# Encoder layer on eight cores: merge stage by 1024 tokens, scores on half arrays, third projection earlier

## The chip, the cores and the metric

One Trainium2 chip, eight cores, each working on three sequences of its own; nothing is exchanged between cores. The time is that of the device in microseconds, on the slowest of the eight cores. The profile is one execution, read on its slowest core, core 5.

## The reference

One layer of an encoder with two mixing branches. Each core has three sequences of 2048 tokens, width 1024. Weights are f32 in HBM; the kernel computes with bf16 operands.

```python
h = rmsnorm(x, g_mix)
q, k, v, f = split(h @ w_in)                       # 1024 + 1024 + 1024 + 512 columns
q, k = rope(rmsnorm(q, g_q)), rope(rmsnorm(k, g_k))      # 8 heads x 2 maps x 64
# per head: two softmax maps, a = p0 - lam * p1, o = rmsnorm(a @ v, g_sub) * (1 - lambda_init)
attn_out = o @ w_attn_br
four_out = real(fft2(f by groups of 128 channels)) @ w_four_br
gates = sigmoid(h @ w_gate + b_gate)               # 2 x 1024 columns
x = x + (gates[0] * attn_out + gates[1] * four_out) @ w_out
x = x + square(relu(rmsnorm(x, g_mlp) @ w_up)) @ w_down  # 4096 columns
```

## The kernel before, in words

Work is cut into fifteen stages, named in `ORDER`. `A0`, `A1`, `A2` are the projections of the three sequences: norm of 16 token tiles of 128, then two passes (`ps`), each over the 16 tiles with k, q and v of four heads, and at the end the Fourier branch. `C00` to `C21` are attention, sequence and half of its queries: eight heads, eight query tiles of 128 each. `D00` to `D21` are gates, merge, output projection and MLP of the same 1024 tokens.

Within attention a query tile has two maps (`m`) of 64 channels against 2048 keys. Before, the queries of a map lie in a buffer whose other 64 rows are zero, so that each score matmul runs over all 128 rows with the keys of both maps; there are eight of 512 columns for each query tile, in four pairs. Each pair fills two banks of PSUM (3 and 4, or 5 and 6, in turn), and one exponential of 1024 elements on ScalarE reads it (L400) and sums its row. VectorE adds the two row sums, makes the coefficients, scales one map and adds the other (L406, L774 to L783). The result is transposed by DMA (`sb_aT<-sb_p`), except in C00, where TensorE does it (`CPE`), and multiplied with the values: 16 matmuls of 256 columns for two query tiles. Four query tiles are a group. It ends with a norm by a matmul of `sb_oout` and four of `sb_dg`, and with one store of `o`; there are 96 groups, 16 to a C stage.

In a D stage the merge runs over two chunks of 512 tokens (`mix`, called with 0 and 1). For each chunk all gate, attention, Fourier and output weights are loaded from HBM, 20 loads of up to 1 MB for both. The MLP uses each weight for all 1024 tokens. A D stage has 1600 matmuls of 512 columns, an A stage 1024 and the Fourier branch's few others.

The order on each engine is made by a list scheduler at build time (`schedule`). It knows each instruction's estimated duration and its dependencies, and picks, on each engine, the ready one with the lowest pair of priority and place in the program. `PRIO` puts C first on TensorE and last on ScalarE and VectorE. A and D share the buffer `sb_wr`, so a later one of them waits until the earlier releases its part; attention has its own buffers and waits only for data. Each engine then runs its list strictly in order.

The weights of the D stages are cast to bf16 in HBM by DMAs that GpSimd issues (`convert`, L522): 25 casts, `CONV` says how many at which points of C00. GpSimd also issues the seven loads of `w_in` and, for every k and q tile, does one addition of the rotary product (L406).

These lines show what the scheduler sorts by:

```python
def prio(ins):
    return (PRIO.get((ins.eng, ins.tag[:1]), 0), ins.idx)
PRIO = {("pe", "A"): 1, ("pe", "D"): 1, ("act", "C"): 1, ("dve", "C"): 1}
```

## Time and profile before

| | us |
|---|---|
| median of 3 runs | 4359.99 |
| lowest and highest | 4291.34, 4568.88 |
| profiled execution, device time | 4293.87 |
| its span on the slowest core | 4292.0 |
| spans of the eight cores | 4252.4 to 4292.0 |

The profiled execution stands near the lowest of the runs, so its span is set against its own device time, 1.9 us above it. In the profile PE is TensorE, PEld its weight loads, DVE VectorE, ACT ScalarE, POOL GpSimd, SP the engine that issues most DMAs. A busy share is an average over stages that are limited by different things. A matmul's record lasts longer than its place in the pipeline: how many start in a stretch says more than how long each lasts.

### The profile page before, as it was taken

Reading aid. Unit: us, or ns where it says so; the run is one execution under the profiler, and the core shown is the slowest. Engines: PE = TensorE matmul, PEld = TensorE weight load, DVE = VectorE, ACT = ScalarE, POOL = GpSimd, SP = SyncE. Lnnn points to the kernel's source line nnn. Section 1 sums busy time; section 2 is a strip of 40 time slices with the busy share of each in tenths; the row PEclk is TensorE's granted clock in tenths of the full one; section 3 lists DMA queues with packets and bytes.
Section 4 is the critical chain, followed back from the end, with each engine's and each line's share of the span. In section 5 each row is a group of like instructions: output and inputs, shape, how many; then the busy total and the mean of one; then the engine's idle time right before and its main releaser. Section 6 shows DMA issues by size and latency. Waiting matters only on the chain.

```text
span 4292.0 us, 57966 instructions; the slowest of 8 cores (4252.4 to 4292.0 us)
## 1 busy us (share of the span) xinstructions
PE 4005.8 (93%) x20756; PEld 1919.7 (45%) x20756; DVE 2569.4 (60%) x4752; ACT 2636.3 (61%) x5220; POOL 309.7 (7%) x228
## 2 busy tenths in 40 slices
PE   6878878899999999999988899999999999999999
PEld 3434433444444444445433344444544444444444
DVE  6667688767756566766658866676665423522522
ACT  5657765687888877888845677788873311311311
POOL 2321034100000000000014300000000000000000
PEclk9989999999999999999999999999999999999999
DMA  7996898659987799977779889988789426625721
GB/s 162 216 175 130 168 214 206 153 156 218 224 158 161 162 221 261 213 157 173 167 187 227 214 187 210 217 198 167 157 169 267 141 75 229 193 79 184 221 81 69
DMA packets 1060366, 769.30 MB, mean 179 GB/s; under 512 B 851696, under 2 KB 988400, under 8 KB 1027696
## 3 DMA queue, kind: packets, MB, share of 16 engines
q1 hardware_dynamic: 1027312, 732.05, 69.1%
q0 software_dynamic: 32768, 33.56, 5.8%
q8 instruction: 165, 2.70, 0.3%
q14 instruction: 121, 0.99, 0.1%
HBM read 485.50 MB, written 130.02 MB: 143 GB/s over the span
## 4 chain that ended last, share of the span: by engine, by line
PE 76%; DMA 13%; ACT 6%; DVE 3%; issue 2%; SPq 0%; POOL 0%; DVEq 0%; ACTq 0%; POOLq 0%
PE pall L389 75%; DMA sb_aT<-sb_p 6%; DMA sb_wr<-sb_wr 4%; ACT sb_p L400 4%; DVE sb_wr L406 2%; ACT sb_wr L400 2%; DMA sb_wr<-w_in 1%; DMA sb_wr<-x 1%; PE pall L546 1%; DMA sb_wr<-rope 0%; DVE sb_sm L627 0%; DMA sb_wr<-rt 0%; DVE sb_p L406 0%; ACT sb_aT L400 0%; ACT L400 0%
## 5 line engine op out<-in xcount | busy, mean ns | idle before, releaser
L389 PE MATMUL pall<-sb_wr 128*128 128x512 bf16 x12672 | 3016.3, 382 | 134.3 <-DVE sb_wr L406 72.6
L389 PEld LDWEIGHTS pall<-sb_wr 128*128 128x128 bf16 x12672 | 1229.1, 98 | 1639.0 <-DVE sb_wr L406 116.5
L400 ACT ACTIVATE sb_p<-pall 128x1024 bf16<-128x1024 f32 x1536 | 1567.6, 1032 | 419.3 <-PE pall L389 277.7
L389 PE MATMUL pall<-sb_kb,sb_qz 128*128 128x512 bf16 x3072 | 919.1, 386 | 81.1 <-ACT sb_p L400 68.1
L406 DVE TENSOR_TENSOR sb_wr<-pall,sb_wr 128x512 f32<-128x512 f32 (+1 forms) x896 | 599.7, 686 | 501.7 <-PE pall L389 452.5
L400 ACT ACTIVATE sb_wr<-pall 128x512 bf16<-128x512 f32 (+3 forms) x784 | 471.8, 606 | 558.0 <-PE pall L389 525.5
L389 PEld LDWEIGHTS pall<-sb_kb,sb_qz 128*128 128x128 bf16 x3072 | 260.7, 98 | 495.7 <-ACT sb_p L400 342.1
L406 DVE TENSOR_TENSOR sb_p<-sb_p 128x2048 bf16<-128x2048 bf16 x384 | 475.8, 1239 | 8.3
L406 DVE TENSOR_TENSOR sb_wr<-sb_wr 128x512 bf16<-128x512 bf16 (+2 forms) x482 | 228.7, 477 | 353.8 <-ACT sb_wr L400 345.7
L406 POOL TENSOR_TENSOR sb_wr<-sb_wr 128x512 f32<-128x512 f32 x192 | 282.1, 1472 | 1863.0 <-DVE sb_wr L406 1839.5
L389 PE MATMUL pall<-sb_aT,sb_vb 128*128 128x256 bf16 x3072 | 378.3, 278 | 18.4 <-DMA sb_aT<-sb_p 15.7
L389 PEld LDWEIGHTS pall<-sb_aT,sb_vb 128*128 128x128 bf16 x3072 | 304.3, 100 | 100.7 <-DMA sb_aT<-sb_p 22.3
L400 ACT ACTIVATION_READ_ACCUMULATOR sb_p<-pall 128x1 f32 x1536 | 330.2, 215 | 0.0
L779 DVE TENSOR_SCALAR sb_p<-sb_p,sb_sm 128x2048 bf16<-128x2048 bf16 x384 | 290.2, 756 | 10.2
L406 DVE TENSOR_TENSOR sb_sm<-sb_sm 128x2 f32<-128x2 f32 (+1 forms) x385 | 67.0, 174 | 382.1 <-ACT sb_p L400 380.3
L400 ACT ACTIVATE sb_wr<-sb_wr,sb_vecs 128x512 f32<-128x512 f32 x192 | 120.5, 710 | 284.7 <-DVE sb_wr L416 284.5
L400 ACT ACTIVATE sb_wr<-sb_wr 128x1024 bf16<-128x1024 f32 (+1 forms) x108 | 114.0, 1057 | 176.8 <-DMA sb_wr<-sb_wr 66.0
L416 DVE COPY sb_wr<-pall 128x512 f32<-128x512 f32 (+1 forms) x200 | 138.0, 690 | 139.7 <-PE pall L389 119.2
L400 ACT ACTIVATE sb_sm<-sb_sm 128x8 f32<-128x8 f32 (+1 forms) x577 | 139.7, 252 | 125.9 <-DVE sb_sm L627 78.7
L406 DVE TENSOR_TENSOR sb_wr<-sb_wr,sb_sm 128x512 bf16<-128x512 f32 x192 | 142.9, 749 | 68.1 <-DMA sb_wr<-sb_wr 61.9
L627 DVE TENSOR_REDUCE sb_sm<-sb_wr 128x8 f32<-128x512 f32 x192 | 130.2, 678 | 48.0 <-ACT sb_wr L400 47.1
L410 DVE SCALAR_TENSOR_TENSOR sb_wr<-sb_wr,sb_sm 128x1024 bf16<-128x1024 f32 x96 | 125.9, 1315 | 29.5 <-ACT sb_sm L400 29.4
(49 smaller groups left out, 1234.0 us busy)
## 6 DMA issues: line engine op xcount, KB each, us to landing
sb_wr<-wb_gate SPq DMA_DIRECT2D x48, 1024.0 KB, 9.2
sb_wr<-wb_up SPq DMA_DIRECT2D x48, 1024.0 KB, 6.0
sb_wr<-wb_down SPq DMA_DIRECT2D x48, 1024.0 KB, 5.8
sb_wr<-x SPq DMA_DIRECT2D x48, 512.0 KB, 5.4
sb_vb<-v SPq DMA_DIRECT2D x48, 512.0 KB, 4.5
sb_kb<-k SPq DMA_DIRECT2D x48, 512.0 KB, 5.1
sb_wr<-x SPq DMA_DIRECT2D x12, 2048.0 KB, 12.2
sb_wr<-wb_attn SPq DMA_DIRECT2D x24, 1024.0 KB, 8.0
```

What stands on the lines that cost most here:

```text
L389: P.op("pe", lambda e: e.matmul(out, lhsT=lhsT, rhs=rhs, start=start, stop=stop), reads, writes, dur=max(0.08, (n + 4) / 2330.0))
L400: r_ = P.op("act", lambda e: e.activation(out=out, in_=in_, func=func, **kw), reads, writes, dur=max(0.25, (n + 205) / 1200.0), table=tb)
L406: return P.op(eng, lambda e: e.tensor_tensor(out=out, in0=in0, in1=in1, op=op), reads, writes, dur=1.43 if eng == "pool" else (n / fast + ...
L410: return P.op("dve", lambda e: e.scalar_tensor_tensor(out=out, in0=in0, scalar=scalar, in1=in1, op0=op0, op1=op1), reads, writes, dur=(n + ...
L416: return P.op(eng, lambda e: e.tensor_copy(out=out, in_=in_), reads, writes, dur=(n + 150) / 960.0)
L546: P.op("pe", lambda e: e.transpose(out, in_, ident), reads + [("cmat",)], writes, dur=0.08)
L627: P.op("dve", lambda e, so=so: e.reduce_sum(out=sm[:, so:so + 8], in_=wvf(A_SQ, 1024).rearrange("p (m d) -> p m d", m=8), axis=AX.X), wvc( ...
L779: P.op("dve", lambda e, P1=P1, sc=sc: e.tensor_scalar_mul(out=P1[:], in0=P1[:], scalar1=sm[:, sc + 7:sc + 8]), rp1 + [("c2", r)], rp1, dur ...
```

## The change

`ORDER` has A2 behind C01 and ahead of D00, where it stood behind C10. A stage's norms are written three tiles ahead of the pass that reads them (`LA`).

The queries and keys of a map now lie on 64 rows, with the two halves of the keys in the two halves of the 128 rows and the queries in both. A score matmul has 64 rows, and matmuls on the upper and the lower half stand in turn. `MMB` issues a batch of them as one entry of the scheduler; its waits are instructions of their own ahead of the first matmul (`nm` over 1). In C01 to C21 (`RT4`) a batch is four matmuls into all four banks, one map of a query tile, and one exponential of 2048 elements reads them. C00 has batches of two and exponentials of 1024. Each key load is two of 64 rows by 2 KB, and the queries are loaded once for each half.

A D stage loads each merge weight once and runs it over both chunks: 9 loads where there were 20. The activations of both chunks, four rows of the MLP's norm and both mixed chunks have places of their own, some of them in the space of the residual, which is loaded later, row by row.

Of the 25 casts twelve are issued in A0's first pass (`CONVA`), the others at two a head of C00.

```diff
-ORDER = "A0 C00 A1 D00 C01 D01 C10 A2 C11 D10 D11 C20 D20 C21 D21"
-CONV = (2, 2, 1, 1, 0, 0)
+ORDER = "A0 C00 A1 C01 A2 D00 D01 C10 C11 D10 D11 C20 D20 C21 D21"
+CONV = (1, 1, 1, 1)
+LA = 3
+RT4 = (1, 2, 3, 4, 5)
+CONVA = (4, 16)
...
-                        if todo and EMBED_WAIT:
+                        if todo and EMBED_WAIT and ins.nm == 1:
                             emb = todo.pop()
...
+        def MMB(mms, reads, writes):
+            def go(e):
+                for out, lhsT, rhs in mms:
+                    r_ = e.matmul(out, lhsT=lhsT, rhs=rhs, start=True, stop=True)
+                return r_
+
+            P.op("pe", go, reads, writes, dur=0.12 + 0.1325 * len(mms)).nm = len(mms)
...
+                    if s == 0 and ps == 0 and CONVA[0] <= t < CONVA[1]:
+                        convert(1, [x_])
...
+                for a in range(2):
+                    DMA("sp", kb[hb_][64 * a:64 * (a + 1), :, :], kr[a], ("kb", hb_, a), [("k_d", s, ps, tg) for tg in range(4)], [("kb", hb_, a)], 262144)
...
+                        def sc_mm(bk, a, c):
+                            ra = slice(64 * a, 64 * (a + 1))
+                            return (bank(bk), qz[hb_][ra, m, qt * 128:(qt + 1) * 128], kb[hb_][ra, m, c * 512:(c + 1) * 512])
+
+                        if s * 2 + half in RT4:
+                            MMB([sc_mm(3 + 2 * a + c, a, c) for c in range(2) for a in range(2)], kq, [bres(3 + i) for i in range(4)])
+                            x_ = ACT(dst[:].rearrange("p (a b) -> p a b", a=4), pall[:, 3:7, :], AF.Exp, [bres(3 + i) for i in range(4)],
...
-                            for c in range(2):
-                                MM(bank(sl + c), qz[hb_][m][:, qt * 128:(qt + 1) * 128], kb[hb_][:, (2 * j + c) * 512:(2 * j + c + 1) * 512], True, True,
+                            MMB([sc_mm(sl + a, a, j) for a in range(2)], kq, [bres(sl), bres(sl + 1)])
...
+            for hf in range(2):
+                bwg = [wl("gate", gi * 2 + hf) for gi in range(2)]
...
+                bwa = wl("attn", hf)
+                if hf == 0:
+                    bwf = wl("four", 0, 4)
+                for c in range(2):
+                    gates(c, hf, bwg)
+                    branches(c, hf, bwa, bwf)
...
+            bwo = [wl("out", ch) for ch in range(2)]
+            loadx(0, 3)
+            for tt in range(4):
+                loadx(1, tt)
+            for c in range(2):
+                outproj(c, bwo)
```

How the scheduler's lists change is shown at three places. The first is TensorE in the middle of the program, an MLP beside attention: `sb_kb,sb_qz` are score matmuls, `sb_wr` those of the D stage, `sb_aT,sb_vb` the products with the values. Before:

```order
L389 MATMUL pall<-sb_aT1,sb_vb0 128x256 x16
L389 MATMUL pall<-sb_kb0,sb_qz00 128x512 x3
L389 MATMUL pall<-sb_wr 128x512 x4
L389 MATMUL pall<-sb_kb0,sb_qz01 128x512 x2
L389 MATMUL pall<-sb_wr 128x512
L389 MATMUL pall<-sb_oout0,sb_cmat 128x512
L389 MATMUL pall<-sb_dg0,sb_epsm 128x128 x4
L389 MATMUL pall<-sb_wr 128x512 x2
```

And in the changed program, at such a place:

```order
L398 MATMUL pall<-sb_aT2,sb_vb0 128x256 x16
L398 MATMUL pall<-sb_wr 128x512
L403 MATMUL pall<-sb_kb1,sb_qz1 128x512 x4
L398 MATMUL pall<-sb_wr 128x512 x4
L398 MATMUL pall<-sb_oout1,sb_cmat 128x512
L398 MATMUL pall<-sb_dg1,sb_epsm 128x128 x4
L398 MATMUL pall<-sb_wr 128x512 x6
L403 MATMUL pall<-sb_kb1,sb_qz1 128x512 x4
L398 MATMUL pall<-sb_wr 128x512 x12
```

Scores stand in fours (L403) where they stood in twos with two to five others between them; now some ten other matmuls, or some few and the sixteen with the values, stand between one batch and the next.

The second place is SP's queue where the input of A2 is first loaded (`sb_wr<-x`; `wb_in` are the projection's weights, `o` the stores of attention). Before, 61 of the 96 stores of `o` stand ahead of it:

```order
L419 DMA o<-sb_oout0 128x512
L419 DMA sb_wr<-x 128x1024 x2
L419 DMA sb_wr<-wb_in 128x4096
L423 DMA_TRANSPOSE sb_aT0<-sb_p00 128x16x128
L423 DMA_TRANSPOSE sb_aT0<-sb_p01 128x16x128
L419 DMA sb_wr<-x 128x1024
```

In the changed program twelve stand ahead of it, and the Fourier part of A1 is still at work:

```order
L436 DMA o<-sb_oout1 128x512
L436 DMA sb_wr<-wb_in 128x4096
L436 DMA sb_wr<-gbc 128x1024
L436 DMA sb_wr<-x 128x1024
L436 DMA sb_wr<-wb_in 128x4096
L436 DMA o<-sb_oout0 128x512
L436 DMA sb_wr<-x 128x1024
L440 DMA_TRANSPOSE sb_wr<-sb_wr 128x8x128
L436 DMA sb_kb0<-k 64x2x1024 x2
```

On TensorE all of A2 is now ahead of the 19th of the 96 groups, and 3382 matmuls of D stages stand behind the last group, where 4709 stood before.

The third place is GpSimd in A0's first pass (`w_in` loads, casts such as `wb_gate<-w_gate`, and the rotary additions). Before, no cast stands among them:

```order
L419 DMA sb_wr<-w_in 128x8x512 x3
L406 TENSOR_TENSOR sb_wr<-sb_wr 128x512 x2
L419 DMA sb_wr<-w_in 128x8x512
L406 TENSOR_TENSOR sb_wr<-sb_wr 128x512 x2
L419 DMA sb_wr<-w_in 128x8x512
L406 TENSOR_TENSOR sb_wr<-sb_wr 128x512 x26
```

In the changed program:

```order
L423 TENSOR_TENSOR sb_wr<-sb_wr 128x512 x2
L436 DMA wb_gate<-w_gate 1024x1x512
L423 TENSOR_TENSOR sb_wr<-sb_wr 128x512
L436 DMA wb_gate<-w_gate 1024x1x512
L423 TENSOR_TENSOR sb_wr<-sb_wr 128x512 x2
L436 DMA sb_wr<-w_in 128x8x512
L423 TENSOR_TENSOR sb_wr<-sb_wr 128x512
L436 DMA wb_attn<-w_attn 1024x1x512
```

A cast stands after every two additions or so, and the second pass's loads of `w_in` stand behind casts.

## Rows read from the trace of the kernel before

**Rows 1.** The page's first part: busy us (share of the span), instructions

```profile
PE 4005.8 (93%) x20756; PEld 1919.7 (45%) x20756; DVE 2569.4 (60%) x4752; ACT 2636.3 (61%) x5220; POOL 309.7 (7%) x228
```

**Rows 2.** Windows view, tail: us; busy us PE, PEld, DVE, ACT, POOL; clock, DMA, GB/s

```profile
3918.00:4264.00 346.00, 345.28 (x1598) 155.72 (x1597) 122.89 (x200) 75.07 (x131) 0.00 (x0) 1.00 0.45 147
```

**Rows 3.** PE in order of time: start, us, instructions (count)

```profile
1902.75 1.91 PE L389 MATMUL pall<-sb_aT,sb_vb 128*128 128x256 bf16 x16
1904.49 1.03 PE L389 MATMUL pall<-sb_kb,sb_qz 128*128 128x512 bf16 x4
...
1906.36 0.60 PE L389 MATMUL pall<-sb_kb,sb_qz 128*128 128x512 bf16 x2
```

**Rows 4.** Windows view, the stretches of the program

```profile
0.00:157.00 157.00, 113.98 (x658) 57.21 (x658) 116.19 (x180) 93.63 (x224) 53.45 (x44) 0.98 0.72 175
157.00:540.00 383.00, 308.10 (x1883) 156.66 (x1884) 245.44 (x446) 258.23 (x505) 61.48 (x52) 0.90 0.88 167
540.00:955.00 415.00, 357.83 (x2063) 175.99 (x2060) 319.06 (x540) 276.78 (x594) 98.71 (x69) 0.98 0.75 183
955.00:2187.00 1232.00, 1209.91 (x6399) 597.80 (x6400) 802.14 (x1633) 1006.77 (x1938) 0.00 (x0) 1.00 0.87 192
2187.00:2412.00 225.00, 184.70 (x824) 77.03 (x822) 179.47 (x273) 119.04 (x308) 81.03 (x54) 0.96 0.88 213
...
3273.00:4292.00 1019.00, 1014.57 (x4694) 457.97 (x4692) 359.25 (x585) 223.42 (x388) 0.00 (x0) 1.00 0.46 148
```

**Rows 5.** PE's groups, 955 to 2187 us: shapes, count, busy us, mean ns, idle before

```profile
L389 PE MATMUL pall<-sb_wr 128*128 128x512 bf16 x3113 | 790.8, 380 | 3.7 <-DVE sb_wr L406 3.7
L389 PE MATMUL pall<-sb_kb,sb_qz 128*128 128x512 bf16 x1510 | 439.0, 381 | 12.5 <-ACT sb_p L400 11.6
L389 PE MATMUL pall<-sb_aT,sb_vb 128*128 128x256 bf16 x1536 | 183.4, 273 | 6.3 <-DMA sb_aT<-sb_p 6.3
L389 PE MATMUL pall<-sb_dg,sb_epsm 128*128 128x128 bf16 x192 | 18.6, 219 | 0.0
L389 PE MATMUL pall<-sb_oout,sb_cmat 128*128 128x512 bf16 x48 | 18.2, 379 | 0.2 <-ACT sb_oout L400 0.2
```

**Rows 6.** DMA issues on SP in order of time, six of them

```profile
954.86 0.50 SPq L419 DMA_DIRECT2D o<-sb_oout  x1
...
2118.25 0.81 SPq L419 DMA_DIRECT2D sb_wr<-x  x2
...
2187.03 0.33 SPq L419 DMA_DIRECT2D o<-sb_oout  x1
...
2412.29 0.38 SPq L419 DMA_DIRECT2D o<-sb_oout  x1
...
2602.11 0.56 SPq L419 DMA_DIRECT2D fr<-sb_wr  x1
...
3273.18 0.33 SPq L419 DMA_DIRECT2D o<-sb_oout  x1
```

**Rows 7.** PE's weight loads of the score matmuls, from the page

```profile
L389 PEld LDWEIGHTS pall<-sb_kb,sb_qz 128*128 128x128 bf16 x3072 | 260.7, 98 | 495.7 <-ACT sb_p L400 342.1
```

**Rows 8.** ScalarE's groups by shape

```profile
L400 ACT ACTIVATE sb_p<-pall 128x1024 bf16<-128x1024 f32 x1536 | 1567.6, 1032 | 419.3 <-PE pall L389 277.7 <-DMA sb_aT<-sb_p 118.5 <-DVE sb_p L406 15.7
L400 ACT ACTIVATE sb_wr<-pall 128x512 bf16<-128x512 f32 x504 | 304.2, 604 | 458.9 <-PE pall L389 452.0 <-DVE sb_dg L783 2.5 <-DVE sb_p L779 1.6
L400 ACT ACTIVATE sb_wr<-sb_wr,sb_vecs 128x512 f32<-128x512 f32 x192 | 120.5, 710 | 284.7 <-DVE sb_wr L416 284.5
```

**Rows 9.** ScalarE in order of time

```profile
1905.19 1.02 ACT L400 ACTIVATE sb_p<-pall 128x1024 bf16<-128x1024 f32 x1 [1.02 <-PE pall L389]
1906.11 0.20 ACT L400 ACTIVATION_READ_ACCUMULATOR sb_p<-pall 128x1 f32 x1
```

**Rows 10.** DMA view: a queue with its share, an issue with its landing time

```profile
q0 software_dynamic: 32768, 33.56, 5.8%
...
sb_wr<-wb_out SPq DMA_DIRECT2D x24, 1024.0 KB, 7.0
```

More of the change, by code:

```diff
@@ L583, in stage_a, with norms @@
             marks = []
[L584 to L587 removed]
+            def norms(n):
+                while len(marks) < min(n, NT):
+                    marks.append(norm_tile(len(marks)))
+                    if s == 0 and len(marks) == 3:
+                        setup()
+            norms(3)
             def wload_in(j, after=()):
```

252 lines of the change are left out of this document (142 added, 110 removed).

## Prediction

> **What bounds the kernel now.** I read the page's busy line first, then the windows by stretch, the DMA issues in order of time, PE's groups in one stretch, and single instructions last. TensorE is busy 4005.8 of 4292.0 us [rows 1]. That alone does not prove a bound, because a busy record holds latency too: a 512-column matmul lasts 380 ns [rows 5], but in the tail 1598 of them start within 346 us, one per 0.2165 us [rows 2]. I count 0.216 us for 512 columns. A 256-column one is half: the run of 16 starts at 1902.75 and the next run at 1904.49, 0.109 each [rows 3].
>
> The stretches differ [rows 4]. From 955 to 2187 us the clock is 1.00 and PE is busy 1209.9 of 1232. By counts this stretch holds 3113 + 1510 + 48 matmuls at 0.216, 1536 at 0.109 and 192 of 128 columns at 0.055, a quarter [rows 5], 1187 us, so 45 us (3.7%) are lost: TensorE is the bound. From 3273 us, when the last attention result is stored [rows 6], to the end, PE works on the merge and MLP stages alone, without a gap. Before 955 us PE is not the bound: busy 114 of 157, 308 of 383 (clock 0.90) and 358 of 415. There the projections' VectorE work and the attention's share the engines. One hole stands in the middle: from 2187 us, the last store of C11, to 2412 us, the first of C20, no head is finished [rows 6], since C20 needs the third projection's q and k; PE does 824 matmuls there and is busy 184.7 of 225, VectorE 179.5 [rows 4].
>
> The transposes and weights keep the DMA engines at 0.87 of their time in the middle stretch and at 0.46 in the tail [rows 4].
>
> **The change, part by part.** All sums are against this execution's span, 4292 us (4294 as device time). The median of the runs shown, 4360, is 1.5% above it; the lowest is 4291. I forecast for an execution like the profiled one.
>
> Score batches. Before, a query tile has eight score matmuls of 512 columns, 8 x 0.216 = 1.73 us. After, it is still eight, on 64 rows each, two at a time in the two halves of the array, in two batches of four. No row shows such a pair. Lower end of a batch: two at once and nothing else, 2 x 0.216 = 0.43 us. Upper end: no overlap, and the array emptied on entering and on leaving. Emptying is what a matmul lasts beyond its spacing, 0.380 - 0.216 = 0.164 us [rows 5], so 4 x 0.216 + 2 x 0.164 = 1.19 us. I take 0.43 + 0.16 + 0.10 = 0.70 us: the pairs overlap, one emptying shows, and one weight load of 98 ns [rows 7], because the batch's wait now stands ahead of its first weight load instead of riding on the matmul. That is nearer the lower end, since the four matmuls are issued back to back.
>
> The Trainium skill's page "TensorEngine Tiling (Array Packing)", section "Tiling Modes", says that changing the tiling mode drains TensorE. No row of this trace shows a change of mode. By that rule each batch pays on the way in and out; without overlap this is the third rival below. The page "TensorE: Matmul & The Clock Gate", Part 3, gives 3.07 times for four 32-row tiles; an estimate from it, 77% of ideal, would make the two pairs 0.56 us, 0.14 under my 0.70.
>
> C00 keeps batches of two (0.216 + 0.164 + 0.098 = 0.48 against 0.43 before): 64 x 4 x 0.05 = 13 us more on PE, in the stretch where PE has idle time. I cost it at nothing.
>
> Exponentials. In five stages one exponential has 2048 elements. 512 take 604 ns and 1024 take 1032 [rows 8], so 2048 take about 1.89, an estimate. A 1024 one holds its banks from 1905.19 to the end of its accumulator read at 1906.31, 1.12 us [rows 9]; 2048 hold them 1.98. But the batch now uses all four banks, so scores cannot be written while ScalarE reads. A turn is 1.98 + 0.05 (read end to the next score matmul, 1906.36 [rows 3]) + 0.70 + 0.10 (the second matmul of the run at 1904.49 ends at 1904.49 + 0.216 + 0.380 = 1905.09, its exponential starts at 1905.19) = 2.83 us. In the order rows the fill between batches is about ten matmuls, 2.16 us, against 2.13 us needed: no slack. Before, the two pairs of banks gave slack. The trace cannot show this wait: below, nothing; above, ScalarE's merge and MLP work in between (second rival).
>
> Third projection. It stands now beside C00, so the hole at 2187 us goes; what is late next is the start of the merge stages, which now wait for it. In the changed PE order its last matmul stands between the 18th and the 19th of the 96 attention groups, after 3066 projection and Fourier matmuls. Before, 16 groups and two projections were done at 955 us [rows 6]. What the third one and two groups add is read from the hole, 225 us, plus 25 for the two groups: 250. Lower end 80: these 252 us of PE work could go into the 175 us in which PE is idle before 955. Upper end 400: all of 2118 to 2602 us, from its first input load to its Fourier result's store [rows 6], less some 85 us of attention done in it (nine groups of four tiles at 2.4 us).
>
> Casts. Software DMA takes 5.8% of 4292 us for 32 casts [rows 10], 7.8 us each. Twelve move into the first 157 us (DMA share 0.72 of 157 = 113 us; + 93 would be 206, over by 49), and leave the next 383 us, where the share is 0.88. GpSimd issues them between its additions, and a cast's wait holds the additions behind it, which VectorE's rotary product needs; the value tile that it waits for precedes them anyway. Between +50 and -50; I take 0.
>
> Shared mixing weights. 66 of 120 loads of the mixing weights go. In the tail nothing waits for them (no matmul there starts late [rows 2]), so nothing is gained there. Beside attention, a share of the 45 us lost. Against that, the second output weight's load (7.0 us to landing [rows 10]) can start only after the last branch and has 32 matmuls, 6.9 us, to hide behind; a few us in each of six halves. Together 0, from -30 to +25. Four MLP-row buffers: nothing, the other 512 tokens' matmuls hide that chain. Score sums: 320 small VectorE additions go, off the path.
>
> **The sum.** To the 18th group: 955 + 250 = 1205 us. From there to the last group: 78 groups of four query tiles = 312 tiles x (2 x 0.70 + 8 x 0.109 + 0.11 for the norm's matmuls = 2.38) = 743 us, with 6224 matmuls of the merge and MLP between them, 1344 us: 2087 us. Loss: 3.7% before; one buffer of banks for two, I take 5%, 104 us. Tail: 3382 matmuls x 0.216 = 731, and 8 for the last store. 1205 + 2087 + 104 + 731 + 8 = 4135 us of span, 4137 us of device time: 3.7% less.
>
> **The rivals.**
> 1. The pairs overlap wholly and the switch hides: 624 batches x 0.27 = 167 us less, 3970. For it: the order puts independent matmuls around each batch. Against it: the wait ahead of the weight load. Chance 0.17.
> 2. TensorE waits for ScalarE at most batches. ScalarE's work for one merge and MLP half is 32 sigmoids and 64 ReLUs, 32 x 0.71 + 64 x 0.604 = 61 us [rows 8]; 3.9 halves beside attention are 239 us, 0.38 us per batch. If half of it falls where the next exponential should start, 624 x 0.19 = 119 us more: 4256, no change to speak of. For it: the tie above. Against it: ScalarE is free 0.85 us of each turn. Chance 0.17.
> 3. The other side: the halves of the array do not work at once, and each batch empties the array twice. 0.49 us x 624 = 306 us more: 4443, slower by 3.5%. It decides from a batch of 0.95 us, where (4294 - 4137) / 624 = 0.25 us are given back. For it: each batch stands between 128-row matmuls, so no switch is shared. Against it: the two halves write different banks. Chance 0.09.
> 4. The third projection and the early casts pile up on VectorE and DMA: 380 instead of 250, 4267. For it: VectorE is busy 319 of 415 us before 955 [rows 4] and DMA 0.88 before. Chance 0.12.
>
> **How the numbers follow.** The forecast, 4137, has the other 0.45, with a spread of some 75 us. A measurement of this kernel can tell about 2% from no change, here below 4208 or above 4380. Faster: 0.43 of the forecast, all of rival 1, 0.02 each of rivals 2 and 4: 0.64. Within 2%: 0.02 + 0.14 + 0.08 = 0.24. Slower: rival 3 and 0.01 + 0.02 of the rest: 0.12. The range, 3950 to 4340, holds rivals 1, 2 and 4 and leaves out rival 3 and the low tail of rival 1.
>
> **What would show it.** A batch of four in PE's order of time should go from its first start to the next run's start in 0.7 us; 0.43 speaks for rival 1, 0.95 or more for rival 3. Idle time of PE put down to the exponentials beyond 100 us in the middle speaks for rival 2. The 18th attention store should be near 1205 us, the last near 3400, and there should be no gap between stores like that of 2187 to 2412. The forecast is wrong if the 18th store comes after 1350 us, or if the stretch from there to the last store takes over 2350 us.

## The result, and the profile after

The changed kernel takes 4231 to 4244 us, against 4290 to 4291 before: ratio 0.988, interval 0.986 to 0.990, so 1.2% faster where 3.7% was forecast. Some runs of every kernel here are disturbed and longer; the comparisons leave them out, and of one kernel (two-bank batches) only the profile of such a run exists. The profiled execution has a span of 4229.9 us, 62 below that of before and 95 above the 4135 of the forecast.

The page after, its busy line, the clock and DMA slices, software DMA's share and the group of score matmuls:

```profile
PE 3847.5 (91%) x20756; PEld 1704.8 (40%) x20756; DVE 2508.5 (59%) x4428; ACT 2541.5 (60%) x3938; POOL 304.3 (7%) x228
...
PEclk9779999999989999999999999999999999999999
DMA  8997598648868787997887988778988764325421
...
q0 software_dynamic: 32768, 33.56, 6.7%
...
L403 PE MATMUL pall<-sb_kb,sb_qz 64*128 64x512 bf16 x3072 | 496.2, 387 | 93.7 <-ACT sb_p L417 71.1
```

Against [rows 1] TensorE's busy time fell by 158 us, and its idle time rose from 286 us (4292.0 - 4005.8) to 382 (4229.9 - 3847.5). The span gained only the difference. So the question is not whether the score batches save work, but where 96 us of idle time came from.

SP's queue after, in order of time: the first, 14th, 15th, 18th and last attention store (`o`), and the Fourier stores (`fr`) that end A1 and A2.

```profile
350.40 0.43 SPq L436 DMA_DIRECT2D o<-sb_oout  x1
...
978.00 0.56 SPq L436 DMA_DIRECT2D fr<-sb_wr  x1
990.73 0.33 SPq L436 DMA_DIRECT2D o<-sb_oout  x1
...
1208.94 0.34 SPq L436 DMA_DIRECT2D o<-sb_oout  x1
...
1320.85 0.44 SPq L436 DMA_DIRECT2D o<-sb_oout  x1
...
1332.96 1.07 SPq L436 DMA_DIRECT2D fr<-sb_wr  x1
...
3474.07 0.33 SPq L436 DMA_DIRECT2D o<-sb_oout  x1
```

The three stretches of the sum can be read off these rows:

| | forecast | measured | difference |
|---|---|---|---|
| start to the 18th attention store | 1205 | 1321 | +116 |
| 18th to last store | 2191 | 2153 | -38 |
| last store to the end | 739 | 756 | +17 |

The gap of [rows 6] is gone from the middle, and the long middle stretch is near the forecast. But the gap has moved with the third projection: between 991 and 1209 us, 218 us, no attention store stands, where before 225 us had none. The error lies ahead of the 18th store. The same stretches in the windows view, with the moved gap (columns as in [rows 4]):

```profile
0.00:300.00 300.00, 166.35 (x842) 73.36 (x843) 141.09 (x210) 113.56 (x272) 70.67 (x62) 0.82 0.99 175
991.00:1209.00 218.00, 187.05 (x873) 81.14 (x872) 193.17 (x294) 117.43 (x300) 90.67 (x62) 0.94 0.84 206
...
978.00:1321.00 343.00, 296.69 (x1512) 128.25 (x1511) 269.38 (x431) 202.36 (x423) 94.47 (x64) 0.95 0.80 196
1321.00:3474.00 2153.00, 2080.35 (x11584) 905.86 (x11581) 1335.22 (x2493) 1616.87 (x2013) 0.00 (x0) 0.99 0.82 183
3474.00:4229.90 755.90, 732.97 (x3370) 329.93 (x3368) 254.34 (x412) 145.57 (x260) 0.00 (x0) 0.99 0.34 114
```

In the first 300 us the DMA engines are full (0.99), TensorE is busy 166 us, with 842 matmuls where before had 1239 in these 300 us, and the granted clock is 0.82 (0.93 before). The loads of `w_in`, which GpSimd issues in one list with the casts, land later there. First their landing and TensorE's wait for them (total us, times, longest us) before, then after:

```profile
sb_wr<-w_in POOLq DMA_DIRECT2D x7, 1024.0 KB, 21.4
PE pall L389 <- DMA sb_wr<-w_in: 22.6, 4, 8.3
...
sb_wr<-w_in POOLq DMA_DIRECT2D x7, 1024.0 KB, 43.3
PE pall L398 <- DMA sb_wr<-w_in: 44.4, 4, 30.6
```

The third projection's stretch, 978 to 1321 us, has TensorE at 0.86 and VectorE at 0.79 of the time. In the moved gap TensorE is busy 187 of 218 us, much as it was in the old one (184.7 of 225 [rows 4]).

The score batches, TensorE in order of time:

```profile
2250.00 0.61 PE L403 MATMUL pall<-sb_kb,sb_qz 64*128 64x512 bf16 x4
2250.54 2.33 PE L398 MATMUL pall<-sb_wr 128*128 128x512 bf16 x10
2252.71 1.91 PE L398 MATMUL pall<-sb_aT,sb_vb 128*128 128x256 bf16 x16
2254.55 0.61 PE L403 MATMUL pall<-sb_kb,sb_qz 64*128 64x512 bf16 x4
2255.09 2.33 PE L398 MATMUL pall<-sb_wr 128*128 128x512 bf16 x10
2257.42 0.61 PE L403 MATMUL pall<-sb_kb,sb_qz 64*128 64x512 bf16 x4
```

From a batch's first start to the next run's start it is 0.54 us; four in turn would take 4 x 0.216 = 0.86. The run of ten at 2255.09 should hand over at 2255.09 + 2.16 = 2257.25 and the batch starts at 2257.42: an entry costs 0.17 us there, and 0.10 behind the 16 matmuls at 2252.71 (16 x 0.109 = 1.74). So a batch takes 0.64 to 0.71 us, where 0.70 was forecast. Narrow windows show the first batch's two pairs and the matmul behind them:

```profile
2250.00 0.39 PE L403 MATMUL pall<-sb_kb,sb_qz 64*128 64x512 bf16 x2
...
2250.21 0.39 PE L403 MATMUL pall<-sb_kb,sb_qz 64*128 64x512 bf16 x2
2250.54 0.39 PE L398 MATMUL pall<-sb_wr 128*128 128x512 bf16 x1
```

Two matmuls start together, the other two one beat of 0.216 us later, and the next run 0.33 us after these, 0.11 beyond its beat. So the pairs overlap wholly (2 x 0.216 = 0.43), and a switch is paid on the way in (0.10 to 0.17) and on the way out (0.11, within the 0.54).

The waits of TensorE from 1340 to 3450 us (total us, times, longest us):

```profile
PE pall L403 <- ACT sb_p L417: 35.5, 28, 4.2
PE pall L398 <- DMA sb_aT<-sb_p: 27.7, 19, 4.5
PE pall L398 <- DMA sb_wr<-wb_out: 3.7, 1, 3.7
```

The exponentials cost 36 us there, far from the 100 that would have spoken for the second rival. And the tail, from 3474 us:

```profile
PE pall L398 <- DMA sb_wr<-sb_wr: 15.3, 2, 7.8
PE pall L398 <- DMA sb_wr<-wb_out: 2.9, 2, 1.8
PE pall L398 <- DVE sb_wr L423: 1.0, 2, 0.5
```

Two MLP stages wait 7.6 us each for the transposes of the MLP's norm; before, the tail's waits came to 0.6 us in all.

### The profile page after: what moved, and what is told of

It reads as the page before. It is cut to its first block, busy times and chain, and to the rows that moved or that the text cites. A ratio compares the mean times of both kernels' runs of the same rounds, so it can differ in the third digit from the quotient of the medians.

```text
span 4229.9 us, 57098 instructions; the slowest of 8 cores (4203.2 to 4229.9 us)
## 1 busy us (share of the span) xinstructions
PE 3847.5 (91%) x20756; PEld 1704.8 (40%) x20756; DVE 2508.5 (59%) x4428; ACT 2541.5 (60%) x3938; POOL 304.3 (7%) x228
## 4 chain that ended last, share of the span: by engine, by line
PE 72%; DMA 14%; ACT 6%; DVE 4%; issue 2%; another core or an unknown queue 1%; POOL 0%; SPq 0%; DVEq 0%; ACTq 0%; POOLq 0%
PE pall L398 62%; PE pall L403 9%; DMA sb_aT<-sb_p 6%; DMA sb_wr<-sb_wr 3%; ACT sb_p L417 3%; DVE sb_wr L423 3%; ACT sb_wr L417 2%; DMA sb_wr<-x 1%; DMA wb_gate<-w_gate 1%; PE pall L557 1%; DMA v<-sb_wr 1%; DMA sb_wr<-wb_out 1%; DVE sb_sm L669 1%; DVE sb_wr L427 0%
## 5 line engine op out<-in xcount | busy, mean ns | idle before, releaser
L398 PE MATMUL pall<-sb_wr 128*128 128x512 bf16 x12672 | 2965.2, 384 | 167.0 <-DVE sb_wr L423 62.5
L398 PEld LDWEIGHTS pall<-sb_wr 128*128 128x128 bf16 x12672 | 1175.1, 99 | 1791.2 <-issue 337.5
L417 ACT ACTIVATE sb_p<-pall 128x2048 bf16<-128x2048 f32 (+1 forms) x896 | 1462.1, 1635 | 572.2 <-PE pall L403 489.3
L423 DVE TENSOR_TENSOR sb_wr<-pall,sb_wr 128x512 f32<-128x512 f32 (+2 forms) x896 | 598.4, 684 | 504.1 <-PE pall L398 422.9
L417 ACT ACTIVATE sb_wr<-pall 128x512 bf16<-128x512 f32 (+3 forms) x784 | 462.6, 599 | 522.2 <-PE pall L398 462.8
L403 PE MATMUL pall<-sb_kb,sb_qz 64*128 64x512 bf16 x3072 | 496.2, 387 | 93.7 <-ACT sb_p L417 71.1
L835 DVE RECIPROCAL sb_sm<-sb_sm 128x1 f32<-128x1 f32 x384 | 62.0, 161 | 400.6 <-ACT sb_p L417 398.6
L403 PEld LDWEIGHTS pall<-sb_kb,sb_qz 64*128 64x128 bf16 x3072 | 106.4, 94 | 426.6 <-issue 424.6
L417 ACT ACTIVATION_READ_ACCUMULATOR sb_p<-pall 128x1 f32 x896 | 180.7, 202 | 0.0
L427 DVE SCALAR_TENSOR_TENSOR sb_wr<-sb_wr,sb_sm 128x1024 bf16<-128x1024 f32 x96 | 140.2, 1470 | 11.7 <-ACT sb_sm L417 11.3
```

Source lines behind the costliest of these rows:

```text
L398: P.op("pe", lambda e: e.matmul(out, lhsT=lhsT, rhs=rhs, start=start, stop=stop), reads, writes, dur=max(0.08, (n + 4) / 2330.0))
L403: r_ = e.matmul(out, lhsT=lhsT, rhs=rhs, start=True, stop=True)
L417: r_ = P.op("act", lambda e: e.activation(out=out, in_=in_, func=func, **kw), reads, writes, dur=max(0.25, (n + 205) / 1200.0), table=tb)
L423: return P.op(eng, lambda e: e.tensor_tensor(out=out, in0=in0, in1=in1, op=op), reads, writes, dur=1.43 if eng == "pool" else (n / fast + ...
L427: return P.op("dve", lambda e: e.scalar_tensor_tensor(out=out, in0=in0, scalar=scalar, in1=in1, op0=op0, op1=op1), reads, writes, dur=(n + ...
L835: P.op("dve", lambda e, sc=sc: e.reciprocal(out=sm[:, sc + 6:sc + 7], in_=sm[:, sc + 5:sc + 6]), [("s2", r)] + ss4, [("r2", r)], dur=0.18)
```

## The experiments

Three causes were under test: the casts moved to the start, a mis-sized third projection, and the edits of the D stage, which cost the tail something. Where the expectations use letters, A is the theory on the casts, B that on the order of stages and C that on the tail. Later a fourth question came up: why the score batches are worth more in one program than in another. A ratio is always to the kernel before, with its 95% interval behind it; the changed kernel has 0.988 (0.986 to 0.990). One part of the change, the norms written ahead (`LA`), was never undone alone.

**One part undone at a time.** First the casts:

```diff
-CONV = (1, 1, 1, 1)
+CONV = (2, 2, 1, 1)
-CONVA = (4, 16)
+CONVA = (0, 0)
```

> The changed kernel with the 25 casts issued as before, four a head of C00 and none in the first pass. Theory A (the twelve early casts fill the DMA engines while the first projection runs, and all that follows starts later): first attention store near 265 us instead of 350, 18th store some 30 to 70 us earlier than 1321, total 4175 to 4215 us. Rival (the casts cost the same wherever they stand, since the DMA engines are also full beside C00): first store earlier, but the 18th within 15 us of 1321 and the total within 15 us of 4244.

Measured: 0.9863 (0.9834 to 0.9891), some 7 us less than the changed kernel, which the intervals do not tell apart. The start does recover: the first attention store is at 256 us, not 350, TensorE's idle time in the first 300 us is 86 us, not 134, and its wait for `w_in` 13.9 us, not 44.4. But the lists are remade, the third projection ends at 1456 instead of 1333 us, with attention going on beside it, and most of the gain is lost there. So the total, 4219 to 4234 us, is nearer to the rival than to the theory; the 18th store comes at 1018 us, as neither said, and can't be compared.

The order of stages:

```diff
-ORDER = "A0 C00 A1 C01 A2 D00 D01 C10 C11 D10 D11 C20 D20 C21 D21"
+ORDER = "A0 C00 A1 D00 C01 D01 C10 A2 C11 D10 D11 C20 D20 C21 D21"
```

> The changed kernel with the stage order of before (A2 behind C10). Theory B (the third projection costs more beside C00 than it did in its old place, and gives back the gain): no slower than 4244, down to 4190 us, with the hole between two attention stores (225 us before) back in the middle. Rival (its move is worth what was forecast, 98 us of idle PE time): 4300 to 4345 us.

Measured: 1.0011 (0.9977 to 1.0045). The move is worth 0.013 x 4291 = 56 us, between the two: theory B, that the move gives back its gain, fails, and the rival's 98 us are too many. About half of the gap is back. Four attention stores stand in the 217 us of the next row, the first of them 110 us after the store that opens it (2155.25 to 2265.81), and TensorE is idle 39 us:

```profile
2155.00:2372.00 217.00, 178.41 (x893) 73.55 (x891) 190.71 (x303) 142.69 (x291) 74.91 (x48) 0.98 0.98 220
```

The merge with all its weights loaded for each 512 tokens:

```diff
-            for hf in range(2):
-                bwg = [wl("gate", gi * 2 + hf) for gi in range(2)]
...
-            for c in range(2):
-                outproj(c, bwo)
+            mix(0)
+            mix(1)
```

> The changed kernel with the D stage of before: every merge weight loaded for each chunk of 512 tokens, token tiles outermost in the output projection, two norm rows. Theory C (the new D stage exposes its norm's transposes and its output weights, 12 us in each of the six): D20 and D21 back from 358 to 346 us each, total 4170 to 4220 us. Rival (sharing the weights relieves the DMA engines beside attention by more than that): tail shorter by 24 us, but the total 4244 to 4290.

Measured: 0.9937 (0.9913 to 0.9961), as the rival said: the new merge is worth some 24 us in all, although it lengthens the tail (the last two D stages take 346 to 348 us each with the old merge, 358 with the new). Its gain is therefore ahead of the tail, in the main beside attention. There, from 1400 to 3400 us with the old merge, the waits are:

```profile
PE pall L403 <- ACT sb_p L417: 45.5, 37, 3.8
PE pall L398 <- DMA sb_aT<-sb_p: 45.0, 24, 5.7
```

91 us in 2000, against 63 in 2110 with shared weights; a transpose lands 5.6 us after its issue (median) instead of 5.1, and the DMA share is 0.90 instead of 0.83.

The output projection by rows of tokens, both halves of the columns of one tile before the next:

```diff
-                for ch in range(2):
-                    for tt in range(4):
+                for tt in range(4):
+                    for ch in range(2):
```

> The changed kernel with token tiles outermost in the output projection, weights still shared. Theory C (PE waits 7.6 us in each D stage for transposes that all come at the end, because output columns are outermost): the wait for sb_wr<-sb_wr in the tail goes, D20 and D21 350 us each, total 4200 to 4230. Rival (the second output weight is then needed sooner, after 8 matmuls instead of 32, and is late): the wait moves to sb_wr<-wb_out, 5 us or more a stage, total within 10 us of 4244.

Measured: 0.9828 (0.9806 to 0.9851), 4213 to 4218 us: 22 us faster than the changed kernel, and no whole kernel below is better. The tail's waits are then

```profile
PE pall L398 <- DMA sb_wr<-wb_out: 7.4, 2, 3.8
```

and the wait for the transposes is gone: with columns outermost a row of tokens is complete only in the second half of the projection, and all four norms of the last 512 tokens come at its end. Theory C holds. This run and the one before have the same loop order, so that their difference, 0.0109 x 4291 = 47 us, is what the shared weights, with the buffers that they need, are worth; the 24 us are what the new loop order left of it.

**The score batches.** The kernel before, with nothing but them:

```diff
-                            for c in range(2):
-                                MM(bank(sl + c), qz[hb_][m][:, qt * 128:(qt + 1) * 128], kb[hb_][:, (2 * j + c) * 512:(2 * j + c + 1) * 512], True, True,
+                        if s * 2 + half in RT4:
+                            MMB([sc_mm(3 + 2 * a + c, a, c) for c in range(2) for a in range(2)], kq, [bres(3 + i) for i in range(4)])
```

> The kernel before with the 64-row score batches of the change and nothing else (old order of stages, old mixing, old casts). Theory (pairs are worth what TensorE's rows say): a batch of four scores starts every 0.54 us plus about 0.1 at its entry, against 0.86 for four scores of the kernel before, so 640 batches save about 130 us; the share of TensorE lost between matmuls rises from 2 to near 5 % in the attention stretch, which gives back 50 to 70 us: 4210 to 4235 us, ratio 0.980 to 0.988. Rival (what the other three runs leave over): undoing the order cost 45 us, undoing the mixing 18 to 24 and undoing the casts gained 10, so that pairs alone would be 0 to 20 us slower than the kernel before: 4290 to 4312 us, ratio 0.999 to 1.005, with all that the batches save given back as waits.

Measured: 0.9974 (0.9958 to 0.999), 11 us faster: between the two, nearer to the rival. TensorE's busy time fell by 139 us, to 3867.2, and its idle time rose by 121. The waits from 955 to 2187 us, where before had 11.6 and 6.3 [rows 5]:

```profile
PE pall L397 <- ACT sb_p L411: 43.7, 33, 4.4
PE pall L392 <- DMA sb_aT<-sb_p: 26.3, 19, 3.8
```

The changed kernel without the batches:

```diff
-                            MMB([sc_mm(3 + 2 * a + c, a, c) for c in range(2) for a in range(2)], kq, [bres(3 + i) for i in range(4)])
...
+                            for c in range(2):
+                                MM(bank(sl + c), qz[hb_][m][:, qt * 128:(qt + 1) * 128], kb[hb_][:, (2 * j + c) * 512:(2 * j + c + 1) * 512], True, True,
```

> The changed kernel with the old score matmuls (all 128 rows, zeros in half of the queries), all else as changed. TensorE's own work grows by about 130 us (640 batches, 0.86 instead of 0.66). Theory (the batches pay only where few transfers run beside them; the shared mixing weights made room): in the attention stretch the waits go from 3.4 % of the time to about 2 %, which gives 30 us back, so the whole is 80 to 110 us longer than the changed kernel: 4315 to 4350 us, ratio to the kernel before 1.005 to 1.014. Rival (the batches are worth as little here as they were alone, 11 us, since the exponentials and the transposes set the pace of attention): 4240 to 4262 us, ratio 0.987 to 0.993, with waits in the attention stretch near 1 %.

Measured: 1.0072 (1.0029 to 1.0115). Here the batches are worth 0.0192 x 4291 = 82 us, as the theory said (80 to 110). Without them the attention stretch, 1400 to 3400 us, has almost no waits:

```profile
PE pall L398 <- ACT sb_p L417: 17.5, 26, 2.5
PE pall L398 <- DMA sb_wr<-sb_wr: 8.1, 1, 8.1
PE pall L398 <- DMA sb_aT<-sb_p: 3.4, 5, 1.7
```

It also shows that order, merge and casts together, without the batches, make the kernel slightly slower than before (31 us). The parts are no sum: undone one by one they cost 82 + 56 + 24 - 7 = 155 us, and together they gained 51.

The same four matmuls in another order, both of the lower rows first:

```diff
-MMB([sc_mm(3 + 2 * a + c, a, c) for c in range(2) for a in range(2)]
+MMB([sc_mm(3 + 2 * a + c, a, c) for a in range(2) for c in range(2)]
```

> The changed kernel with the four matmuls of a score batch in another order: both of the lower 64 rows, then both of the upper 64 rows, where the change alternates. Theory (the halves overlap only for neighbours in the queue): only the middle two overlap, a batch takes 0.65 to 0.75 us from start to start where it took 0.54, and 640 batches cost 70 to 130 us more than the changed kernel: 4310 to 4370 us. Rival 1 (each half has a queue of its own and runs ahead whatever the order): within 8 us of the changed kernel, 4235 to 4250. Rival 2 (ScalarE's 1.88 us a batch sets the pace and TensorE's batches don't): also within 15 us, but with 0.65 us or more between starts in the rows.

Measured: 0.9867 (0.9848 to 0.9886), no different from the changed kernel, and the same 0.54 us:

```profile
2250.01 0.61 PE L403 MATMUL pall<-sb_kb,sb_qz 64*128 64x512 bf16 x4
2250.55 2.33 PE L398 MATMUL pall<-sb_wr 128*128 128x512 bf16 x10
```

The first rival is right in time: the halves need not be fed in turn. Which two of the four start together the record does not show.

Two-bank batches in every stage:

```diff
-RT4 = (1, 2, 3, 4, 5)
+RT4 = ()
```

> The changed kernel with two-bank batches of two 64-row scores in all six attention stages, where the change has four-bank batches in five. Theory (a batch costs about 0.1 us at its entry, and ScalarE's two short exponentials take longer than a long one): 640 more entries cost 50 to 70 us, ScalarE works 110 us more, and TensorE waits for it less often since two buffers take turns, 71 down to 30 us: 15 to 45 us longer in all, 4255 to 4290 us. Rival (the single four-bank buffer is what holds TensorE up): 10 to 40 us shorter, 4200 to 4230 us.

Measured: 4311 us, from a single run and so without an interval: some 70 us longer, more than the theory said, and not shorter. ScalarE's exponentials with their accumulator reads take 1563.6 + 322.5 us (1536 of 1024 elements) against 1200.3 + 261.8 + 180.7 in the changed kernel. TensorE's wait for exponentials over the whole span is 62 us against 71 (59 on core 2 of the same profile, whose span is 4301.9 us): the single set of four banks is hardly what holds it up.

**Does the DMA load decide what a batch is worth?** Two attempts put the transfers that sharing saves back in, without the old merge. The first copies each mixing weight within HBM ahead of its load:

```diff
+                DMA("sp", dup_d[i], src[b], ("dup", i), [("wb", nm, b)], [("dup", i)], 1 << 20)
```

> The changed kernel with every mixing weight also copied once within HBM, to a place that nobody reads, just ahead of its load: 54 transfers of 1 MB more, as many as the sharing had saved; the arithmetic is unchanged. Theory (the saved transfers are what lets the transposes of the probabilities land in time): the DMA share of the attention stretch goes from 0.83 back to about 0.90, TensorE's waits there from 3.4 to about 5 %, those for the transposes from 28 to 40 us or more, and the whole is 25 to 45 us longer: 4262 to 4290 us. Rival (the transfers are covered, and the sharing pays by its order of matmuls or its evictions): within 10 us of the changed kernel, 4232 to 4250 us.

Measured: 4511 us at the least, outside both. The copies wait for nothing but the casts, so the scheduler put the first 39 of them ahead of the seventh attention store, and the run cannot answer the question. What it shows is another thing: with the DMA engines at 1.08 from 300 to 700 us TensorE is busy half of the time, at a clock of 0.74.

```profile
300.00:700.00 400.00, 202.85 (x1227) 97.32 (x1228) 181.36 (x325) 193.44 (x375) 44.22 (x34) 0.74 1.08 183
```

The second writes each weight back from its place on the chip, so that the transfer cannot start before the merge stage:

```diff
+                DMA("sp", dup_d[i], wvb(r * SL, SL), ("dup", i), wvc(r * SL, SL), [("dup", i)], 1 << 20)
```

> The changed kernel with every mixing weight also written back once, from its place on the chip to a place in HBM that nobody reads: 54 transfers of 1 MB more, which can only start when the load has landed, so that they stand beside the merge stages in the lists and not at the start. Theory (the transfers saved by sharing are what lets the transposes land in time for the score batches to pay): the DMA share of the attention stretch rises from 0.83 to about 0.90, TensorE's waits there from 3.4 to about 5 %, the whole is 20 to 45 us longer than the changed kernel: 4262 to 4290 us. Rival (the transfers are covered, and what the sharing gains it gains by its order of matmuls and evictions): within 10 us, 4232 to 4252 us.

Measured: 0.9972 (0.9945 to 0.9999), 39 us longer: the total of the theory. But not by its path. The DMA share is 0.88 and a transpose lands after 5.4 us, yet the waits from 1340 to 3450 us are

```profile
PE pall L404 <- ACT sb_p L418: 32.9, 27, 3.7
PE pall L399 <- DMA sb_aT<-sb_p: 25.7, 15, 3.7
PE pall L399 <- DMA sb_wr<-o: 18.6, 3, 7.4
```

those for exponentials and transposes are unchanged, and new ones stand before the loads of attention results (18.6 us, against 1.8 in the changed kernel). That 54 transfers of 1 MB, 18 of them in the tail, cost some 40 us is shown; that they cost it through the transposes is not, and the new waits speak against it. A write-back also stands in SP's queue ahead of later loads, which it can delay; the run does not part that from the load on the DMA engines.

**The casts and the third projection.** All casts but the first left out:

```diff
+        conv = conv[:1]
...
-                src = {"gate": wb_gate, "attn": wb_attn, "four": wb_four, "out": wb_out}[nm]
-                return wload(src[b].rearrange("p (k n) -> p k n", k=k), k, [("wb", nm, b)])
+                return wload(wb_gate[0].rearrange("p (k n) -> p k n", k=k), k, [("wb", "gate", 0)])
```

> The changed kernel with 24 of the 25 casts of MLP weights left out; every MLP weight read is the first cast weight, so the results of the MLP stages are not the reference's, and all loads are of the same size. Theory (the casts fill the DMA engines up to 300 us and hold up the first attention): the first attention store comes at 255 to 275 us instead of 350, the second Fourier store near 945 instead of 978, and the whole is 40 to 80 us shorter than the changed kernel: 4160 to 4205 us. Rival (the work delayed at the start is made up from the pool of ready work, as moving the casts back showed with 10 us): first store early all the same, but the whole only 10 to 25 us shorter: 4218 to 4235 us.

Measured: 0.9592 (0.9564 to 0.962), 124 us less than the changed kernel, more than either expected. The first attention store comes at 301 us, later than both said. SP's queue, the Fourier stores and the 18th attention store:

```profile
451.03 0.57 SPq L436 DMA_DIRECT2D fr<-sb_wr  x1
...
830.79 0.43 SPq L436 DMA_DIRECT2D fr<-sb_wr  x1
...
1210.73 0.57 SPq L436 DMA_DIRECT2D fr<-sb_wr  x1
1218.85 0.57 SPq L436 DMA_DIRECT2D o<-sb_oout  x1
```

Most of the gain, 102 us, stands before the 18th store: of all that a run left out, the casts cost the projection stretches most. (All weight loads of the D stages read one place in HBM here, which the run does not part from the casts.) From A1's Fourier store to A2's it is 380 us even here, where it was 355, with one attention group more in it; and here too there is a gap, of 190 us, between two attention stores. So it is not the casts that make the third projection long.

The third sequence's Fourier branch left out:

```diff
+            if s == 2:
+                P.op("dve", lambda e: e.memset(sm[:, 3:4], 0.0), hAll, hT_all + [("hTt", t) for t in range(NT)] + [("hx", s)])
+                DMA("sp", fr_d[s], wvb(F_FR, 8192).rearrange("p (g t) -> p g t", g=4), "frs", wvc(F_FR, 8192), [("fr_d", s)], 2097152)
+                return
```

> The changed kernel without the matmuls of the third sequence's Fourier branch (its projection passes stay, and a store of the same size): 280 matmuls of 512 columns, 60 us of TensorE, and their evictions are left out, so sequence 2's result is not the reference's. Theory (this part is what my sum of 250 us left out, and it runs badly, one 0.6 to 0.9 of the time busy): the 18th attention store comes 85 to 110 us sooner than in the changed kernel (1210 to 1236), and the whole is 80 to 110 us shorter: 4130 to 4165 us. Rival (only its own matmuls cost, the rest of the gap is the passes): the whole 50 to 65 us shorter, 4178 to 4195 us, with the 18th store at 1255 to 1270.

Measured: 0.9747 (0.9719 to 0.9775), 57 us less. The two Fourier stores are at 972.06 and 1226.90 us, 255 apart instead of 355: so the branch takes 100 us from one store to the other. But the lists are remade: three of the five groups now stand behind A2, the 18th attention store, at 1313, is hardly earlier and later than both said, and the total loses just the branch's 60 us of matmuls. For the total the rival is right; that the branch is what the prediction's sum missed, this run does not show. The passes alone, in that run:

```profile
972.00:1227.00 255.00, 204.70 (x1019) 90.31 (x1037) 220.37 (x333) 141.93 (x350) 96.83 (x64) 0.95 0.84 206
```

VectorE is busy 0.86 of this window and TensorE 0.80: VectorE is the fuller of the two. That it sets the pace was not tested.

Three more places for the casts, all with the output projection by rows:

```diff
-CONVA = (4, 16)
+CONVA = (0, 0)
-CONV = (1, 1, 1, 1)
+CONV = (2, 2, 1, 1)
```

with the placing of before;

> The changed kernel with the casts where they were and the output projection by rows of tokens, the two edits that each gained. Theory (they act at different ends of the program, so the gains of 10 and 25 us add): 4195 to 4212 us, ratio 0.977 to 0.982, and the last stages are 349 us each. Rival (a remade list takes the first gain back): 4213 to 4235 us, not better than the output projection alone.

with `CONV = (0, 0, 1, 1)`, all of them beside the second projection;

> The changed kernel with the output projection by rows of tokens and all 25 casts beside the second sequence's projection, none in the first pass or beside the first attention. Theory (the casts cost time only where the DMA engines are full, so they are free where their share was 0.65 to 0.75): the idle time of TensorE in the first 300 us falls from 133 to about 80 us and does not come back, 50 us less than the run with the output projection alone: 4155 to 4185 us. Rival (what the start gains is lost again where the third projection runs, since the lists are remade and it then stands later, as in the two runs with the casts moved back): 4200 to 4235 us.

and with `CONV = (1, 1, 0, 1)`, spread over the first attention and the second pass of the second projection.

> The changed kernel with the output projection by rows of tokens, 16 casts beside the first attention and 9 in the second pass of the second sequence's projection, none in the first pass. Theory (casts are free only where the DMA engines have room): between the placing in the first pass and the one beside the second projection alone, 4175 to 4205 us. Rival (taken back later): 4200 to 4235 us, and within 15 us of the run with all casts beside the second projection.

Measured: 0.9839 (0.9765 to 0.9912), 0.9974 (0.9962 to 0.9986) and 0.9833 (0.9811 to 0.9854), against 0.9828 with the changed kernel's placing. For the first and the third the total is in the rival's range, though the third is 60 us from the second, where the rival had them alike. The second is 63 us longer than leaving the casts at the start, longer than either said. TensorE's busy time shows where, here from 600 to 1000 and from 1000 to 1500 us with all casts beside the second projection:

```profile
600.00:1000.00 400.00, 302.39 (x1773) 139.33 (x1800) 270.16 (x484) 259.91 (x500) 83.25 (x65) 0.89 0.93 162
1000.00:1500.00 500.00, 397.65 (x2097) 170.01 (x2136) 392.58 (x652) 366.31 (x600) 100.39 (x64) 0.92 0.93 209
```

98 and 102 us idle, against 55 and 50 in the changed kernel. No place tried is free, and none is shown to be better than the first pass.

Idle time of TensorE (length of a window less its busy time, from the windows view), us:

| | 0-300 | 300-1000 | 1000-1500 | 1500-2000 | 2000-2500 | 2500-3400 | 3400-end | all |
|---|---|---|---|---|---|---|---|---|
| before | 81 | 95 | 12 | 10 | 55 | 30 | 4 | 286 |
| changed | 134 | 109 | 50 | 14 | 19 | 33 | 25 | 382 |
| batches alone | 82 | 127 | 24 | 25 | 84 | 59 | 7 | 407 |
| changed, no batches | 121 | 87 | 43 | 11 | 5 | 17 | 23 | 307 |
| changed, old order | 133 | 103 | 21 | 17 | 86 | 36 | 23 | 418 |
| changed, old merge | 129 | 104 | 70 | 14 | 26 | 53 | 7 | 402 |
| changed, casts as before | 86 | 115 | 81 | 14 | 18 | 24 | 23 | 361 |
| changed, one cast | 75 | 84 | 38 | 17 | 12 | 32 | 22 | 279 |

The gap's 55 us (column 2000-2500) went down by 36, but the third projection carries 39 more to its new place (1000-1500). The casts put 53 us into the first 300. Where TensorE is not the bound, the batches turn much of the work they save into idle time: 45 us more before 1500 with the batches alone, and 41 more with them than without in the changed kernel.

## Why the prediction was wrong, and where it was right

**Third projection: 250 us (wrong, the main error).** The step read what A2 adds from the hole, 225 us, plus 25 for two groups. But the hole of [rows 4] holds 824 matmuls, some 100 of them attention's, and A2 has about 1050: the rest, above all its Fourier branch, was read from nowhere. [Rows 6] showed it, since the Fourier result is stored at 2602 us, 190 us after the hole's end. From A1's Fourier store to the 18th attention store it took 343 us, 93 more than the step had. The hole itself came along at nearly its old length, 218 us, and 112 us follow it up to the 18th store, where the step had 25. By count the 1512 matmuls of the stretch are some 275 us at their spacing. So some 25 of the 93 are groups that the start had left undone (13 were stored by A1's Fourier store, where the sum had 16 at 955 us), and 68 are lost time, a fifth of the stretch. 250 us were just the matmuls of A2 and two groups with no loss at all, while the hole itself had shown a loss of a fifth (184.7 busy of 225). What the lost time waits for stays open: the longest of TensorE's waits there are for VectorE (22.8 us), whose share is 0.79. The fourth rival's 380 was near, but of its two reasons the casts fall, since without them the stretch is no shorter; VectorE was not tested. The move as a whole is worth 56 us, by the run with the old order.

**Casts: 0, between +50 and -50 (wrong in place, nearly right in total by luck).** The working had twelve casts overfill the first 157 us by 49 us, and let the later relief cancel it. The start did lose that: 53 us more idle time in 300 us, 22 us of it in waits for `w_in`, whose loads land after 43.3 us and not 21.4; the first store came 88 us later, and A1 finished at 978 instead of 947 us with 13 groups stored where 15 had been. That is the rest of the 116 us: 978 against the 955 of the sum, 23, and the 25 us of groups. Undone, the move gave back some 7 us only, since the third projection's new list has 81 us of idle time from 1000 to 1500 us and not 50; that is not the relief that the working counted on.

**Four MLP-row buffers: nothing (wrong).** The other 512 tokens' matmuls were to hide the norm's chain. They do for the first chunk; for the second there is nothing left behind it but the MLP, and with columns outermost its four transposes come last: 7.6 us a stage, 15 of the 17 us that the tail is over its sum. Turning two loops removed it.

**Shared mixing weights: 0, from -30 to +25 (too small).** The merge as changed gains 24 us, which the range holds only because the loop order took 22 us away. At the same loop order sharing gains 47 us, in the main ahead of the tail.

**Score batches: 0.70 us, loss 5% (right).** 0.54 plus an entry of 0.10 to 0.17. The parts are a little other than said: 0.43 for the pairs as taken, and then a switch on entering and one of 0.11 on leaving, where the sum had one emptying of 0.16 and a weight load of 0.10. From 1340 to 3450 us the matmuls by count (6101 and 77 at 0.216, 610 batches at 0.54, 2432 of 256 columns at 0.109, 308 at 0.055) are 1946 us of 2110, 7.8% less; with some 0.12 of entry for each batch counted in, 2019, so 4.3% are lost, where 5% was taken. The middle stretch came out 38 us under its sum. The last store (3474 against "near 3400") came as said once the start is set aside. The Trainium skill's page "TensorEngine Tiling (Array Packing)", section "Tiling Modes", has the array drained at a change of mode; the rows agree, with 0.10 to 0.17 us on the way into a batch and 0.11 on the way out. The estimate from the Trainium skill's page "TensorE: Matmul & The Clock Gate", Part 3, was 0.56 us for the two pairs, and 0.54 was measured, the way out included.

**The rivals.** The first (624 x 0.27 less) is right that the pairs overlap wholly and falls with the switch, 0.10 to 0.17 us in and 0.11 out; the third is right that a switch is paid both ways and falls with the pairs that start together. The second, ScalarE late at most batches, holds neither here (36 us in the middle) nor with two-bank batches. With the batches alone in the old program it is nearest: TensorE waits 151 us for exponentials over the span (71 in the changed kernel), and the gain is 11 us. What I did not see is that this rival's chance depended on the other edits: the same batches are worth 11 us in the old program and 82 in the new one. The old program keeps the gap in the middle (84 us idle in 2000-2500) and, with the old merge, fuller DMA engines (0.90 from 1000 to 3400 us, against 0.82). How much of the difference is the transfers' and how much the order's stays open.

**The size.** +68 (third projection) +48 (start) -38 (middle) +17 (tail) = +95 us of span, the whole error. The direction was right, the size a third of that forecast. The prediction's two limits, the 18th store after 1350 us or over 2350 us from there to the last, were too wide to catch it: neither came. Of its other signs, "no gap between stores like that of 2187 to 2412" did fail: it stands at 991 to 1209 us.

## What to carry to other kernels

When a stage is moved, count all of its instructions at its measured efficiency, from its first load to its last store; a visible hole is only the part that nothing covers, and a stage's idle time can move with it, as it did here. A faster instruction saves time only where its engine is the bound: everywhere else it comes back as a wait, so the same edit can be worth 11 us or 82 us, depending on what else was changed. When background transfers are moved, look at what stands behind them in the same queue. Loops that complete rows early let the chain behind them start early, at no cost in work.

## What the runs showed of the hardware

64-row matmuls on the two halves of the array start two at a time, whatever their order in the queue: four of 512 columns take 0.54 us to the next run's start, both alternating and one half first. Entering such a batch cost 0.10 to 0.17 us here, and leaving it 0.11, which the 0.54 includes.

Casts between places in HBM were the dearest background work here: without 24 of them the kernel is 124 us of 4240 shorter, though they are off every engine's list but GpSimd's issues. With twelve of them ahead of and between the `w_in` loads, at a DMA share of 0.99, these landed 43.3 us after their issue instead of 21.4.

In two stretches with the DMA engines at 0.99 and 1.08 and TensorE busy 0.55 and 0.51 of the time, the mean granted clock was 0.82 and 0.74 of 2.4 GHz, a mixture of its two levels (1.2 and 2.4 GHz), where it was 0.99 in the attention stretch.
